# Summing the experts' results into the tokens on TensorE, step by step, in place of a scatter to HBM and a weighted read-back at the end

### What does this kernel compute?

```python
def moe_ffn(h, w_router, router_bias, w_gate, w_up, w_down):
    ...
    wts = jnp.take_along_axis(scores, idx, axis=-1)
    wts = wts / jnp.sum(wts, axis=-1, keepdims=True)
    ...
    def expert_block(args):
        xb, e = args
        hid = jax.nn.silu(xb @ w_gate[e]) * (xb @ w_up[e])
        return hid @ w_down[e]

    ys = lax.map(expert_block, (xs, blk_e)).reshape(n_rows, d)
    out = jnp.zeros((n_tok, d), h.dtype).at[row_tok].add(ys * row_w[:, None].astype(h.dtype))
    return out.reshape(b, s, d)
...
        x = x + g2[:, None, :] * moe_ffn(h, w_router, router_bias, w_expert_gate[l], w_expert_up[l], w_expert_down[l])
    return rms_norm(x, final_norm_w)
```

### Which lines change?

The scatter, `y_dram`, the read-back and the weighted sums at the end are gone. The list of the pairs now gives for each step and row the token and, by a second small product, its weight. In each step VectorE builds `spread`, a matrix of 128 rows by 512 tokens that holds a row's weight in the column of its token and zero elsewhere. Right behind the down products, PE multiplies it with `yb` in eight products (four tiles of tokens, two halves of the width) into two PSUM banks by turns, and VectorE adds each into `x2`. The gate and up products now use one PSUM bank in place of two by turns, and `yb` has one buffer in place of two. ScalarE's last norms wait on the adds of the last step.

```diff
@@ sync
-            for s in range(2):
-                sp.wait_ge(y_stored[s], 16 * ((n_valid + 1 - s) // 2))
-            for i in range(NT):
-                for s in range(2):
-                    if i >= 2:
-                        sp.wait_ge(x3_ready, i - 1)
-                    sp.dma_start(yg[2 * (i % 2) + s], y_dram[T * s + P * i:T * s + P * i + P, :]).then_inc(yg_loaded[i % 2], 16)
@@ gpsimd
+            pool.wait_ge(ranked, 1)
+            pool.iota(iota_tok, pattern=[[1, T]], base=0, channel_multiplier=0, allow_small_or_imprecise_dtypes=True).then_inc(tok_iota, 1)
...
-            def scatter(q, s, n):
-
-                pool.wait_ge(y_ready, 2 * q + 2)
-                pool.tensor_copy(step_dst[s][:], row_list[:, bass.ds(q + LIST_STEP, 1)]).then_inc(ids_ready, 1)
-                pool.wait_ge(ids_ready, n + 1)
-                pool.sem_inc(passed)
-                pool.indirect_dma_start(out=y_dram, out_offset=bass.IndirectOffsetOnAxis(ap=step_dst[s][:], axis=0),
-                                        in_=yb[s], in_offset=None, bounds_check=2 * T - 1, oob_is_err=False)\
-                    .then_inc(y_stored[s], 16)
@@ tensor
+            def list_sum(ps, v):
+
+                pe.wait_ge(list_terms, 2 + v)
+                for s in range(2):
+                    for i in range(NT):
+                        mm = pe.matmul(ps[:, 0:LIST_STEP], in_row[:, s, i, :], list_term[v][:, s, i], start=(s == 0 and i == 0),
+                                       stop=(s == 1 and i == NT - 1))
+                mm.then_inc(list_added, 1)
+
+            list_sum(bank[2], 0)
+            list_sum(proj_ps[1], 1)
...
+            def add_up(q):
+
+                pe.wait_ge(spread_ready, q + 1)
+                pe.wait_ge(y_ready, 2 * q + 2)
+                for o, (i, half) in enumerate(SUM_ORDER):
+                    if not (isinstance(q, int) and q == 0 and o < 2):
+                        pe.wait_ge(added, 8 * q + max(o - 1, 0))
+                    pe.matmul(SUM_BANK[o % 2][:], spread[:, P * i:P * i + P], yb[:, 512 * half:512 * half + 512], start=True, stop=True)\
+                      .then_inc(summed, 1)
...
                     mm.then_inc(down_done, 1)
+                add_up(q)
@@ scalar
+            n_last = act.value_load(n_steps_u[0:1, 1:2], min_val=MIN_STEPS - 1, max_val=N_STEP - 1)
             for i in range(NT):
-                act.wait_ge(x3_ready, i + 1)
+                act.wait_ge(added, 8 * n_last + (2 * i + 2))
@@ vector
+            def add_rows(q, which):
+
+                for o in which:
+                    i, half = SUM_ORDER[o]
+                    part = x2[:, i, 512 * half:512 * half + 512]
+                    dve.wait_ge(summed, 8 * q + (o + 1))
+                    dve.tensor_tensor(part, part, SUM_BANK[o % 2][:], ALU.add).then_inc(added, 1)
+
-            def step_dve(q, s, first):
+            def step_dve(q):
                 dve.wait_ge(gu_act, q + 1)
-                dve.tensor_tensor(e_hid, e_act, GU_BANK[s][:, F_EXP:2 * F_EXP], ALU.mult).then_inc(hid_ready, 1)
-                if not first:
-                    dve.wait_ge(y_stored[s], 8 * (q - s))
+                dve.tensor_tensor(e_hid, e_act, GU_BANK[:, F_EXP:2 * F_EXP], ALU.mult).then_inc(hid_ready, 1)
+                dve.tensor_copy(row_now, row_vals[:, bass.ds(q, 1), :].rearrange("p b v -> p (b v)")).then_inc(now_ready, 1)
+                dve.wait_ge(now_ready, q + 1)
+                dve.tensor_scalar(spread, iota_tok, row_now[:, 0:1], row_now[:, 1:2], ALU.is_equal, ALU.mult).then_inc(spread_ready, 1)
                 for half in range(2):
                     c = slice(512 * half, 512 * half + 512)
                     dve.wait_ge(down_done, 2 * q + half + 1)
-                    dve.tensor_tensor(yb[s][:, c], bank[4 + half][:], bc_gate2[:, c], ALU.mult).then_inc(y_ready, 1)
+                    dve.tensor_tensor(yb[:, c], bank[4 + half][:], bc_gate2[:, c], ALU.mult).then_inc(y_ready, 1)
+                add_rows(q, range(2 * NT))
...
             for i in range(NT):
-                a, b = yg[2 * (i % 2)], yg[2 * (i % 2) + 1]
-                dve.wait_ge(yg_loaded[i % 2], 32 * (i // 2 + 1))
-                d(dve.scalar_tensor_tensor(x2[:, i, :], a, pair_s[:, i, 0:1], x2[:, i, :], ALU.mult, ALU.add))
-                d(dve.scalar_tensor_tensor(x2[:, i, :], b, pair_s[:, i, 1:2], x2[:, i, :], ALU.mult, ALU.add), x3_ready)
                 if i:
                     last_norm(i - 1)
```

More of the change, by code:

```diff
@@ L95, in build @@
           w_router, router_bias, w_expert_gate, w_expert_up, w_expert_down, final_norm_w,
-          h2_dram, y_dram, stat_dram, weight_dram, mod_dram, out):
+          h2_dram, stat_dram, weight_dram, mod_dram, out):
     x_dram = x.rearrange("a (i p) d -> p (a i) d", p=P)
@@ L134, in build @@
         step_of_blk, col_of_blk = apart[0:N_EXP, 0:N_BLK].bitcast(F32), sb("col_of_blk", [N_EXP, N_BLK])
-        entry = sb("entry", [P, 2, 2, NT])
+        entry = sb("entry", [P, 2, NT])
         rows = sb("rows", [N_ROWS, P])
@@ L354, in build @@
         hidT = place("late", F_EXP).rearrange("p (j t) -> p j t", j=2)
-        yb = [place("late", D) for _ in range(2)]
+        yb = place("late", D)
         h2T = hT
@@ L367, in build @@
         hot = [gate_sb[:, 1, 256 * s:256 * s + 256].rearrange("p (i e) -> p i e", i=NT) for s in range(2)]
-        both_hot = place("late", NT * N_EXP).rearrange("p (i e) -> p i e", i=NT)
-        hot_sum = place("late", NT * N_EXP).rearrange("p (i e) -> p i e", i=NT)
+        iota_tok = place("late", T)
+        both_hot = iota_tok[:, 0:NT * N_EXP].rearrange("p (i e) -> p i e", i=NT)
+        hot_sum = iota_tok[:, NT * N_EXP:2 * NT * N_EXP].rearrange("p (i e) -> p i e", i=NT)
+        spread = gate_sb[:, 0, :]
         picked = place("late", NT * N_EXP).rearrange("p (i e) -> p i e", i=NT)
@@ L378, in build @@
         at_row = place("late", NT * N_EXP).rearrange("p (i e) -> p i e", i=NT)
-        pair_s = sm(8).rearrange("p (i s) -> p i s", i=NT)
+        pair_s = sm(8).rearrange("p (s i) -> p s i", s=2)
         pair_z = sm(4)
@@ L386, in build @@
         blk_new = place("late", N_BLK)[0:1].bitcast(U32)
-        n_steps_u = sb("n_steps_u", [1, 1], U32)
+        n_steps_u = sb("n_steps_u", [1, 2], U32)
         n_steps = sb("n_steps", [P, 4])
-        row_list = place("late", 2 * LIST_STEP).bitcast(U32)
+        row_list = place("late", LIST_STEP).bitcast(U32)
+        row_vals = place("late", 2 * LIST_STEP).rearrange("p (b v) -> p b v", v=2)
+        row_now = place("late", 2)
         in_row = xgT[1].rearrange("p k t -> p (k t)").rearrange("p (s i r) -> p s i r", s=2, i=NT)
         in_step = place("late", 2 * NT * LIST_STEP).rearrange("p (s i b) -> p s i b", s=2, i=NT)
-        list_term = place("late", 2 * NT * 2 * LIST_STEP).rearrange("p (s i v b) -> p s i v b", s=2, i=NT, v=2)
+        list_term = [place("late", 2 * NT * LIST_STEP).rearrange("p (s i b) -> p s i b", s=2, i=NT) for _ in range(2)]
         step_tok = [sb(f"step_tok{i}", [P, 1], U32) for i in range(AHEAD)]
-        step_dst = [sb(f"step_dst{i}", [P, 1], U32) for i in range(2)]
         step_of, row_of = (place("late", 2 * NT).rearrange("p (s i) -> p s i", s=2) for _ in range(2))
@@ L398, in build @@
         f_sq, f_var, f_std, f_rstd = sm(8), sm(8), sm(8), sm(8)
-        GU_BANK = (bank[2], bank[3])
+        GU_BANK = bank[2]
+        SUM_BANK = (bank[3], proj_ps[1])
+        SUM_ORDER = [(i, half) for i in range(NT) for half in range(2)]
         out_ring = [w_ring[1][:, D * i:D * i + D] for i in range(NT)]
-        yg = [w_ring[0][:, D * i:D * i + D] for i in range(4)]
         gate_done, gate_out, merge_done, merge_out = sem("gate_done"), sem("gate_out"), sem("merge_done"), sem("merge_out")
@@ L422, in build @@
         down_done, y_ready = sem("down_done"), sem("y_ready")
-        y_stored = [sem(f"y_stored{i}") for i in range(2)]
-        yg_loaded, x3_ready = [sem(f"yg_loaded{i}") for i in range(2)], sem("x3_ready")
+        tok_iota, now_ready, spread_ready = sem("tok_iota"), sem("now_ready"), sem("spread_ready")
+        summed, added = sem("summed"), sem("added")
         out_ready_, out_stored = sem("out_ready"), sem("out_stored")
@@ L580, in _ @@
                       allow_small_or_imprecise_dtypes=True).then_inc(consts_ready, 1)
-            pool.iota(entry[:, 0], pattern=[[0, 2], [P, NT]], base=-T, channel_multiplier=1,
-                      allow_small_or_imprecise_dtypes=True).then_inc(consts_ready, 1)
-            pool.iota(entry[:, 1], pattern=[[T, 2], [P, NT]], base=-2 * T, channel_multiplier=1,
+            pool.iota(entry[:], pattern=[[0, 2], [P, NT]], base=-T, channel_multiplier=1,
                       allow_small_or_imprecise_dtypes=True).then_inc(consts_ready, 1)
@@ L615, in _ @@
             n_valid = pool.value_load(n_steps_u[0:1, 0:1], min_val=MIN_STEPS, max_val=N_STEP)
-            pool.wait_ge(list_ready, 2)
+            pool.wait_ge(list_ready, 1)
             def gather(q, s, n):
```

(51 more changed lines are left out.)

### What does the profiler show before the change?

One profiled execution on the slowest core, in us unless ns is written; L12 is line 12 of the kernel. 1 busy time (PEld: TensorE's weight loads), 2 busy tenths in 40 slices (PEclk: granted clock), 3 DMA queues, 4 the chain that ended last, 5 costly groups with the idle time before them and its releaser, 6 DMA issues.

```text
span 1586.0 us, 14956 instructions
## 1 busy us (share of the span) xinstructions
PE 1350.2 (85%) x5502; PEld 653.1 (41%) x5502; DVE 415.9 (26%) x849; ACT 301.9 (19%) x581; POOL 64.4 (4%) x122
## 2 busy tenths in 40 slices
PE   5999998988899999999999999999983567767661
PEld 2444544434444555544455555644452122222120
DVE  1003334334463773300201023111254000000004
ACT  2114122222363231201302031100110000000002
POOL 2000000000000000000000010000001011101110
PEclk9999999988999999999999999999995888987996
DMA  9123232122131212112211212152116999999994
GB/s 347 54 83 129 107 106 87 34 93 106 55 118 41 80 41 79 67 53 71 89 53 55 92 44 78 48 191 93 60 54 245 407 380 394 388 414 357 401 397 165
DMA packets 98950, 244.00 MB, mean 154 GB/s; under 512 B 8912, under 2 KB 34768, under 8 KB 93776
## 3 DMA queue, kind: packets, MB, share of 16 engines
q1 hardware_dynamic: 92080, 229.95, 39.2%
q0 software_dynamic: 5904, 11.14, 2.0%
q10 hardware_dynamic: 912, 2.16, 0.4%
HBM read 303.45 MB, written 12.12 MB: 199 GB/s over the span
## 4 chain that ended last, share of the span: by engine, by line
PE 72%; DMA 14%; DVE 5%; SPq 4%; ACT 3%; issue 2%; ACTq 0%; DVEq 0%; POOLq 0%; POOL 0%
PE proj_ps L748 20%; PE proj_ps L765 14%; PE proj_ps L745 12%; DMA branchT<-in_w_expert_up 11%; PE proj_ps L770 7%; PE bank L1067 4%; PE bank L1016 3%; SPq L503 3%; DMA w_ring<-in_w_in 1%; PE bank L904 1%; PE bank L870 1%; PE bank L1082 1%; PE proj_ps L664 1%; PE bank L974 1%; PE bank L843 1%
## 5 line engine op out<-in xcount | busy, mean ns | idle before, releaser
L748 PE MATMUL proj_ps<-hT,w_ring 128*128 128x512 f32 x736 | 325.9, 603 | 2.7 <-DMA w_ring<-in_w_in 2.7
L765 PE MATMUL proj_ps<-hT,w_ring 128*128 128x512 f32 x512 | 226.1, 594 | 2.0 <-ACT arena L1135 1.1
L1067 PE MATMUL bank<-w_ring,arena 128*32 128x512 f32 x480 | 143.4, 753 | 84.5 <-DMA branchT<-in_w_expert_up 83.3
L748 PEld LDWEIGHTS proj_ps<-hT,w_ring 128*128 128x128 f32 x736 | 141.2, 194 | 180.0 <-issue 176.0
L745 PE MATMUL proj_ps<-w_ring,hT 128*128 128x512 f32 x448 | 199.0, 603 | 5.0 <-DMA w_ring<-in_w_in 2.8
L765 PEld LDWEIGHTS proj_ps<-hT,w_ring 128*128 128x128 f32 x512 | 95.7, 190 | 117.2 <-issue 113.2
L1067 PE MATMUL bank<-hT,arena 128*32 128x512 f32 x240 | 143.2, 753 | 0.0
L1067 PE MATMUL bank<-branchT,arena 128*32 128x512 f32 x240 | 143.2, 753 | 0.0
L745 PEld LDWEIGHTS proj_ps<-w_ring,hT 128*128 128x128 f32 x448 | 101.1, 227 | 100.4 <-issue 79.0
L770 PE MATMUL proj_ps<-branchT,w_ring 128*128 128x512 f32 x256 | 115.1, 592 | 0.0
L1067 PEld LDWEIGHTS bank<-w_ring,arena 128*32 128x32 f32 x480 | 31.7, 133 | 192.2 <-DMA branchT<-in_w_expert_up 99.3
(11 more groups left out here) (395 smaller groups left out, 1253.4 us busy)
## 6 DMA issues: line engine op xcount, KB each, us to landing
w_ring<-in_w_in SPq DMA_DIRECT2D x18, 2048.0 KB, 7.6
w_ring<-in_w_expert_gate SPq DMA_DIRECT2D x60, 512.0 KB
w_ring<-in_w_expert_up SPq DMA_DIRECT2D x60, 512.0 KB
arena<-in_w_expert_down SPq DMA_DIRECT2D x30, 1024.0 KB
branchT<-in_w_expert_down SPq DMA_DIRECT2D x30, 1024.0 KB
w_ring<-in_w_ada SPq DMA_DIRECT2D x10, 2048.0 KB, 9.3
w_ring<-in_w_in SPq DMA_DIRECT2D x16, 1024.0 KB, 5.2
hT<-in_w_expert_gate SPq DMA_DIRECT2D x30, 512.0 KB
```

The costliest lines, as they stand in the source:

```text
L748: mm = pe.matmul(ps[:], w[:, k, P * m:P * m + P], hT[:, k, :], start=(k == 0), stop=(k == KD - 1))
L765: mm = pe.matmul(proj_ps[0][:], g_slot[slot][:, k, c0:c0 + P], hT[:, k, :], start=(k == 0), stop=(k == KD - 1))
L1067: mm = pe.matmul(GU_BANK[s % 2][BLK * c:BLK * c + BLK, :], xgT[s % 2][:, k, BLK * c:BLK * c + BLK], w_wide[c][:, :, k, :], start=(k == 0), ...
```

### How fast was the old version?

| quantity | value |
|---|---|
| median of 3 runs | 1586.06 us (1583.84 to 1586.77) |
| profiled execution, its own time | 1587.97 us |
| its span in the profile | 1586.0 us |
| PE busy | 1350.2 us (85%) |
| DVE busy | 415.9 us (26%) |
| ACT busy | 301.9 us (19%) |
| chain of waits: PE | 72% |
| chain of waits: DMA | 14% |
| moved by DMA | 244.00 MB |

### What happened to the run time?

Run time stayed within half a per cent, up by 0.33%.

The kernel with the change takes 1590.24 us (median of 12 runs, 1588.21 to 1594.7), the kernel before beside it 1586.35 us. The ratio is 1.0033, 95% interval 1.0022 to 1.0044: slower by about a third of a per cent, where 1570 us had been forecast. The profiled execution has a span of 1591.7 us against 1586.0 us.

The account below looks back on a forecast made before the run. The prediction took the kernel, where the change acts, to be bound by the experts' weights, with DMA full at 414 GB/s. Its sum was 1586 - 10 (scatter) - 13.7 (end) + 8 (light steps) = 1570 us, range 1560 to 1582.

Parts of the forecast that it names:

- The failed step: Experts' stage: full steps absorb the sum at no cost, light steps pay 2 us in each of about four, 8 us.
- The price of one product: Sum on PE, each step: eight matmuls of 0.43 us, VectorE adds of 0.69 us set the pace, PE held some 6 us.
- The light steps: Steps of 19 us with fewer new experts: PE's 15.0 plus 6 us exceeds 19, charged 2 us in about four.
- The full steps: Steps of 25 us with DMA full: over 9 us of PE idle, so the sum costs nothing.
- The scatter's bytes: DMA-bound stage: removing the scattered 4.2 MB saves 10 us at 414 GB/s.
- The end: From the last VectorE scaling to the span's end: 32.1 us become 18.4 us, 13.7 us less.
- The way to the other side: Between down and next gate products: weight buffers released later, DMA queue runs dry; 45 us against 24, 1607 us; slower 0.09.

### Why was the prediction wrong?

**The main cause.** The change takes 34 us away and puts 39 us back. With the products and adds of the sum left out and all else of the change kept, the kernel took 1553.73 us (0.9787 of the kernel before); with them it takes 1590.24 us (1.0033 of it), and the difference of the ratios is 39 us. They hold PE for 8.45 us in every step between the down products and the next gate products, where 3.46 us were idle in a full step. In steps that need few new weights, PE's own round rises from at most 16.0 us to 21.96 us and becomes the bound, and DMA, full at 389 GB/s over the experts' stage before, falls to a share of 0.91 and 356 GB/s.

**The failed step: what the sum costs in the experts' stage.** The forecast let the full steps absorb the sum and charged 2 us in each of about four light steps, 8 us in all. From the first to the last step's gate-and-up multiply on VectorE, the stage took 295.6 us without the sum and 327.6 us with it, so this term was 32 us. It was mis-sized twice: a product was priced at half of its time, and PE's round in a light step was set against the wrong interval. Against the kernel before (310.6 us) the stage grew by 17.0 us where 2 us less had been forecast, and the end fell by 7.8 us and not by 13.7.

**The price of one product.** The forecast took a 128x128 by 128x512 product in f32 as 0.43 us, from a row of the chain of waits that says 3.43 us for x8. Those eight were records, and the code there has four products: an f32 product leaves two records of 0.43 us each. The sum's 120 products are 240 records, and a product takes 0.86 us where nothing stands between two of them. So not the adds (0.69 us each) but PE's passes set the pace, and PE was held 8.45 us a step, not "some 6 us". With the adds cut to one column the time stayed at 1588.72 us, and the products stood 0.86 us apart. With the sum in bf16, one record a product, PE was held 5.50 us and the kernel took 1581.06 us, 0.9958 of the kernel before in place of 1.0033. That is 12 us less, net of what this run lost by a lower clock. The Trainium skill, "FP8 and Floating Point Precision", section TensorE Precision Notes, says that true f32 takes four passes through the array. The trace agrees: at a granted clock of 1.00, which is 2.4 GHz, 0.86 us are about 2060 cycles, four for each of the 512 columns. The time of a lone bf16 pass is not shown, as the adds paced that run.

**The light steps: mis-counted and mis-sized.** There are six of them and not four, with intervals of 16.0 to 18.9 us before. They took 103.1 us in all before, 108.2 us with the change but without the sum, and 135.0 us with the sum, which adds 26.8 us to them. The forecast had taken a window of 19 us for a light step and its 15.0 us of busy PE for PE's need. The real intervals were shorter, and part of that busy time was PE at a low clock behind its own waits; at full clock PE is busy 12.38 us a light step (in the kernel without the sum, in an interval of 15.50 us). The right question was how long PE's round is with no wait for DMA, 21.96 us, and how many intervals lie under it. Even with PE held for no more than had been forecast, as with the sum in bf16 (5.50 us), the light intervals took 132.3 us and the time was 1581, not 1570 us. Part of that is the clock, 0.88 over the stage of that kernel against 0.97 with the sum in f32.

**The full steps: right but for 5 us.** They were said to absorb the sum. The eight longer intervals took 187.5 us without it and 192.6 us with it (207.5 us before the change, scatter included). In a window of 25 us PE is busy 21.49 us where it had 15.54, at the same DMA share of 1.02. A full step can also give back what the light one ahead of it lost: one such pair took 15.50 and 25.26 us without the sum and 21.95 and 21.96 us with it, 3.2 us more for both and not 6.45. The pair's 43.9 us are two of PE's rounds.

**The scatter's bytes: right in kind, somewhat small.** Forecast was 10 us less in the DMA-bound stage. Without the sum the stage fell from 310.6 to 295.6 us, 15 us, with DMA at a share of 1.00. DMA moved 396 GB/s there, against 389 before, and by an estimate from these two rates that is the other 5 us. Why the rate rose was not tried.

**The end: 7.8 us less, not 13.7.** From the last step's last scaling to the end of the span there were 32.1 us before and 24.3 us after. The norms and stores took 11.1 us as forecast. The products and adds took 9.25 us, scaling included, against 7.3, for the same reason as above. And 3.98 us were missing from the sum: VectorE's loop has room for more steps than the 15 that have work, and it skips the empty rounds one by one. In the kernel before, VectorE waited 9.17 us for the read-back at this place, so these rounds cost nothing there. With its loop cut after 16 rounds the idle time was gone, and the ratio to the kernel before fell from 1.0033 to 1.0008.

**The way to the other side** was named with the wrong mechanism. It was said that weights released late would let the DMA queue run dry in every step. With the sum moved between the halves of the next gate products, which frees the first half's weights at once, the kernel still took 1585.37 us (0.9985 of the kernel before, so the place had cost 8 of the 39 us), and its light intervals 20.9 to 21.0 us, in one of which PE was busy for 19.73 us and the DMA share was 0.88. DMA does run short, but mainly because PE has more work in a light step than DMA has.

### What carries over to other kernels?

An average bound hides two kinds of steps. Before work is put into an engine's idle time, work out that engine's round without any outside wait, add the new work, and compare it with every interval and with neighbouring ones taken in pairs, not with the mean of the stage. Take the cost of a product from a row whose number of products is known from the code, since one f32 product is two records. And when a long wait is removed, look for what had been running under it, here the empty rounds of a loop.

### What did the hardware show beyond that?

The granted clock gave part of a saving back. With the sum in f32 PE was kept busy, and the gate products behind it ran at 0.62 us a record; the granted clock over the experts' stage rose from 0.87 before to 0.97. With the sum in bf16 PE waited 0.21 us before most products, and the gate products that followed ran at 1.07 us a record with a granted clock of 0.53 over 3.2 us, nearly all of it at the lower level of 1.2 GHz. The Trainium skill, "TensorE: Matmul & The Clock Gate", section A second HAM failure mode: psum-queue depth-cycling, describes such a loss of clock from short idle times between groups of products. This trace agrees in kind, with the idle times between single products.

Skipping an empty step costs about 0.5 us on VectorE, an estimate: 3.98 us of idle time went when eight of the nine empty rounds were left out.
